# Mixture-of-experts loop: low weight halves ahead of the last block's weighting, two half-width accumulators with a scatter each, weights packed by partition

**Profile.** One profiled execution on the slowest core, in us unless ns is written; L12 is line 12 of the kernel. 1 busy time (PEld: TensorE's weight loads), 2 busy tenths in 40 slices (PEclk: granted clock), 3 DMA queues, 4 the chain that ended last, 5 costly groups with the idle time before them and its releaser, 6 DMA issues.

```text
span 1518.7 us, 22694 instructions
## 1 busy us (share of the span) xinstructions
PE 1388.8 (91%) x7589; PEld 1034.3 (68%) x7590; DVE 873.3 (58%) x1635; ACT 532.7 (35%) x1017; POOL 471.3 (31%) x586
## 2 busy tenths in 40 slices
PE   4999987999999989999999899999999999999950
PEld 1546554766777766444435788898988989989950
DVE  5279786677576783254348455445455454454446
ACT  0300235777777767121120233223233223232212
POOL 1000259323242322234400233333333333333327
PEclk9999997999999999999999999999999999999985
DMA  9844310000000011611243699959799798884453
GB/s 321 297 139 139 111 32 0 1 1 1 0 1 28 3 40 49 222 42 42 78 181 121 230 347 344 277 131 294 201 344 287 214 291 226 250 257 102 97 149 155
DMA packets 133221, 229.49 MB, mean 151 GB/s; under 512 B 6285, under 2 KB 100870, under 8 KB 133126
## 3 DMA queue, kind: packets, MB, share of 16 engines
q1 hardware_dynamic: 117302, 170.67, 32.3%
q0 software_dynamic: 15872, 58.20, 16.3%
HBM read 187.96 MB, written 42.47 MB: 152 GB/s over the span
## 4 chain that ended last, share of the span: by engine, by line
PE 55%; DMA 22%; DVE 10%; ACT 4%; issue 4%; POOL 3%; DVEq 1%; SPq 1%; POOLq 0%; ACTq 0%
DMA acc_rows<-arena,id_out 20%; PE psum L700 9%; PE psum L591 6%; PE psum L711 4%; PE psum L615 4%; PE psum L1189 4%; PE psum L1206 3%; PE psum L1382 2%; PE psum L1342 2%; PE psum L1366 2%; PE psum L1385 2%; PE psum L1367 2%; PE psum L1368 2%; PE psum L1383 2%; DVE arena L972 2%
## 5 line engine op out<-in xcount | busy, mean ns | idle before, releaser
L700 PEld LDWEIGHTS psum<-arena 128*128 128x128 f32 x2560 | 292.2, 193 | 12.6 <-issue 9.1
L700 PE MATMUL psum<-arena 128*128 128x128 f32 x2560 | 295.5, 277 | 4.7 <-issue 3.0
L972 DVE SCALAR_TENSOR_TENSOR arena<-psum,w_now,gates 128x512 f32<-128x512 f32 x108 | 76.1, 746 | 189.3 <-DMA acc_rows<-arena,id_out 169.7
L711 PE MATMUL psum<-parts 128*128 128x512 f32 x648 | 163.5, 401 | 15.3 <-DVE parts L965 15.3
L763 ACT ACTIVATE arena<-psum 128x128 f32<-128x128 f32 x108 | 30.0, 278 | 350.7 <-PE psum L700 350.7
L711 PEld LDWEIGHTS psum<-parts 128*128 128x128 f32 x648 | 118.7, 190 | 42.0 <-DVE parts L965 18.9
L1521 ACT ACTIVATE arena<-psum 128x512 f32<-128x512 f32 x160 | 95.6, 597 | 81.2 <-PE psum L1368 77.5
L1053 POOL DMA_INDIRECT acc_rows<-arena,id_out x54 | 107.4, 1988 | 27.2 <-issue 27.2
L591 PE MATMUL psum<-arena 128*128 128x512 f32 x256 | 112.8, 600 | 1.5 <-DVE arena L1787 1.5
L1946 POOL TENSOR_TENSOR prob_parts<-arena,prob_parts 128x512 fp32r<-128x512 f32 x43 | 60.6, 1410 | 158.9 <-ACT prob_parts L1523 158.9
L743 ACT ACTIVATE arena<-psum,mod 128x128 f32<-128x128 f32 x220 | 82.9, 457 | 59.7 <-PE psum L681 59.7
(11 more groups left out here) (287 smaller groups left out, 2391.7 us busy)
## 6 DMA issues: line engine op xcount, KB each, us to landing
arena<-in_exp_wg SPq DMA_DIRECT2D x24, 1024.0 KB, 9.0
arena<-in_exp_wu SPq DMA_DIRECT2D x24, 1024.0 KB, 12.5
arena<-in_exp_wd SPq DMA_DIRECT2D x24, 1024.0 KB, 15.5
arena<-in_ada_w SPq DMA_DIRECT2D x19, 1024.0 KB, 5.2
arena_b<-in_exp_wg SPq DMA_DIRECT2D x8, 1024.0 KB, 9.1
arena_b<-in_exp_wu SPq DMA_DIRECT2D x8, 1024.0 KB, 13.0
arena_b<-in_exp_wd SPq DMA_DIRECT2D x8, 1024.0 KB, 16.2
arena_b<-in_ada_w SPq DMA_DIRECT2D x5, 1024.0 KB, 12.4
```

Source lines behind the costliest of these rows:

```text
L700: mm = nc.tensor.matmul(bank(f, P, m * P), w[:, k, f * P:(f + 1) * P], xeT[:, k, :], start=k == 0, stop=k == KD - 1)
L711: mm = nc.tensor.matmul(bank(4 + h), a[:, k, :], w[:, k, HALVES[h]], start=k == 0 and term == 0, stop=k == 1 and term == 2)
L972: ins = stt(ye[:, HALVES[h]], bank(4 + h), w_now[:, 0:1], gates[:, 1, HALVES[h]], ALU.mult, ALU.mult)
```

**Old kernel.**

| what | value |
|---|---|
| time, median of 3 | 1516.96 us (1511.53 to 1519.34) |
| the profiled execution's own time | 1520.69 us |
| its span | 1518.7 us |
| granted TensorE clock, mean | 0.972 of full speed |
| busy over the span: TensorE / VectorE / ScalarE / GpSimd | 91% / 58% / 35% / 31% |
| first and last L972 (two per block) | 864.5 us, 1465.4 us |
| TensorE busy, 900 to 1450 us, by six windows | 532.5 us of 550, clock 1.00 |
| DMA share of its 16 engines, 900 to 1400 us, by windows of 100 us | 0.92, 0.79, 0.92, 0.91, 0.72 |
| gather L1021, median from issue to landing | 7.3 us |
| scatter L1053, median from issue to landing | 9.8 us |
| DMA packets / bytes | 133221 / 229.49 MB |
| of them under 2 KB | 100870 |

**Task.**

```python
def _swiglu(t, wg, wu, wd):
    return (jax.nn.silu(t @ wg) * (t @ wu)) @ wd

def _moe(h, router_w, router_bias, exp_wg, exp_wu, exp_wd, sh_wg, sh_wu, sh_wd):
    ...
    gates = jnp.einsum('tk,tke->te', w, jax.nn.one_hot(eidx, N_EXPERTS)).astype(t.dtype)

    def add_expert(acc, xs):
        g_e, wg_e, wu_e, wd_e = xs
        return acc + g_e[:, None] * _swiglu(t, wg_e, wu_e, wd_e), None

    out, _ = lax.scan(add_expert, _swiglu(t, sh_wg, sh_wu, sh_wd),
                      (gates.T, exp_wg, exp_wu, exp_wd))
...
        zl = _post_norm(zl, _moe(_modulate(zl, mod_l[3], mod_l[4]), *moe_p),
                        mod_l[5], ln2_g[l], ln2_b[l])
```

**Patch.** The two weightings of a block (one per 512 columns) move from the end of its own turn of VectorE's loop to the start of the next, so at a change of expert the subtraction for the low weight halves comes before them. The accumulator becomes two tensors of 512 columns each; each has its own scatter, semaphore and row numbers, and the weighting of a half waits for the scatter of that half alone. The first weighting of all is of a block with weight 0. GpSimd's fill of the spare accumulator rows ahead of the first gather is four DMAs in place of one. The accumulator is written and read back in two DMAs a tile. The host lays gate, up and down weights out so that each partition's 8 KB of each is contiguous.

```diff
-        acc_dram = nc.dram_tensor("acc_rows", [SEQ + P, D], F32, kind="Internal").ap()
+        acc_dram = [nc.dram_tensor(f"acc_rows{h}", [SEQ + P, D // 2], F32, kind="Internal").ap() for h in range(2)]
...
             def expert(e, slot, which=(0, 1, 2)):
                 for n in which:
-                    dst, src = ((wg[slot], exp_wg), (wu[slot], exp_wu), (wd[slot], exp_wd))[n]
-                    sp.dma_start(dst, src[e].rearrange("(k p) f -> p k f", p=P)).then_inc(weights_in[slot], 16)
+                    dst, piece = cut(slots[slot] + 2048 * n, 2048), slice(2048 * n, 2048 * (n + 1))
+                    sp.dma_start(dst, exp_w[e][:, piece]).then_inc(weights_in[slot], 16)
...
-                sp.dma_start(acc_dram[t * P:(t + 1) * P, :], z1[:, t, :]).then_inc(acc_out, 16)
+                for h in range(2):
+                    sp.dma_start(acc_dram[h][t * P:(t + 1) * P, :], z1[:, t, HALVES[h]]).then_inc(acc_out, 16)
...
-            sp.wait_ge(scattered, total * 16 + 16)
+            for h in range(2):
+                sp.wait_ge(scattered[h], total * 16 + 32)
             for t in range(LT):
-                sp.dma_start(z1[:, t, :], acc_dram[t * P:(t + 1) * P, :]).then_inc(acc_in[t], 16)
+                for h in range(2):
+                    sp.dma_start(z1[:, t, HALVES[h]], acc_dram[h][t * P:(t + 1) * P, :]).then_inc(acc_in[t], 16)
...
-            V.memset(w_now[:, :], 0.0).then_inc(y_ready, 1)
+
+            def weigh(n):
+
+                V.tensor_copy(w_now[:, :], wts[:, bass.ds(n, 1)]).then_inc(w_ready, 1)
+                dve.wait_ge(edown, n + 1)
+                dve.wait_ge(w_ready, n + 1)
+                for h in range(2):
+                    dve.wait_ge(scattered[h], n * 16 + 16)
+                    stt(ye[:, HALVES[h]], bank(4 + h), w_now[:, 0:1], gates[:, 1, HALVES[h]], ALU.mult, ALU.mult)\
+                        .then_inc(y_ready[h], 1)
+
+            total = dve.value_load(nb_tab[0:1, 2 * E:2 * E + 1], min_val=1, max_val=BLOCKS)
             with dve.Fori(0, E // 4) as g:
                 for s in range(4):
...
                         ins = tt(wd_lo[:, k, :], wd[slot][:, k, :], wd_hi[:, k, :].bitcast(F32), ALU.subtract)
                     ins.then_inc(wlo_ready, 1)
                     with dve.Fori(0, n) as j:
-                        dve.wait_ge(y_ready, first + j + 1)
-                        V.tensor_copy(w_now[:, :], wts[:, bass.ds(first + j, 1)]).then_inc(w_ready, 1)
+                        weigh(first + j)
+                        dve.wait_ge(y_ready[1], first + j + 1)
                         for f in range(2):
...
                         keep_rows()
-                        dve.wait_ge(edown, first + j + 2)
-                        dve.wait_ge(scattered, (first + j) * 16 + 16)
-                        dve.wait_ge(w_ready, first + j + 1)
-                        for h in range(2):
-                            ins = stt(ye[:, HALVES[h]], bank(4 + h), w_now[:, 0:1], gates[:, 1, HALVES[h]], ALU.mult, ALU.mult)
-                        ins.then_inc(y_ready, 1)
-
+            weigh(total)
...
-            nc.gpsimd.dma_start(acc_dram[SEQ:SEQ + P, :], zero_rows).then_inc(scattered, 16)
+            for h in range(2):
+                for r in range(2):
+                    nc.gpsimd.dma_start(acc_dram[h][SEQ + 64 * r:SEQ + 64 * (r + 1), :], zero_rows[0:64, HALVES[h]])\
+                        .then_inc(scattered[h], 16)
...
                 fetch()
-                pool.wait_ge(scattered, b * 16 + 16)
-                nc.gpsimd.tensor_copy(id_out[:, :], ids[:, bass.ds(b, 1)]).then_inc(id_step, 1)
-                pool.wait_ge(id_step, b * 2 + 4)
-                pool.wait_ge(y_ready, b + 2)
-                carry(1)
-                nc.gpsimd.indirect_dma_start(
-                    out=acc_dram, out_offset=bass.IndirectOffsetOnAxis(ap=id_out[:, 0:1], axis=0),
-                    in_=ye, in_offset=None, compute_op=ALU.add).then_inc(scattered, 16)
+                for h in range(2):
+                    pool.wait_ge(scattered[h], b * 16 + 32)
+                    carry(1 + 2 * h)
+                    nc.gpsimd.tensor_copy(id_out[h][:, :], ids[:, bass.ds(b, 1)]).then_inc(id_out_step[h], 1)
+                    pool.wait_ge(id_out_step[h], b + 1)
+                    pool.wait_ge(y_ready[h], b + 2)
+                    carry(2 + 2 * h)
+                    nc.gpsimd.indirect_dma_start(
+                        out=acc_dram[h], out_offset=bass.IndirectOffsetOnAxis(ap=id_out[h][:, 0:1], axis=0),
+                        in_=ye[:, HALVES[h]], in_offset=None, compute_op=ALU.add).then_inc(scattered[h], 16)
...
+    up = [arrays.pop(n).reshape(E, KD, P, FE).transpose(0, 2, 1, 3).reshape(E, P, KD * FE) for n in ("exp_wg", "exp_wu")]
+    down = arrays.pop("exp_wd").reshape(E, 2, P, D).transpose(0, 2, 1, 3).reshape(E, P, 2 * D)
+    arrays["exp_w"] = np.ascontiguousarray(np.concatenate(up + [down], axis=2))
```

More of the change, by code:

```diff
@@ L218, in build @@
           pool_scale, conv_dw, conv_b, conv_ln_g, conv_ln_b, conv_pw, w_out, ln1_g, ln1_b,
-          router_w, router_bias, exp_wg, exp_wu, exp_wd, sh_wg, sh_wu, sh_wd, ln2_g, ln2_b,
+          router_w, router_bias, exp_w, sh_wg, sh_wu, sh_wd, ln2_g, ln2_b,
           const, zero_rows, out):
@@ L356, in build @@
         wts = sb("wts", [P, BLOCKS + LT])
-        id_in, id_out, w_now = sb("id_in", [P, 1], I32), sb("id_out", [P, 1], I32), sb("w_now", [P, 1])
+        id_in, w_now = sb("id_in", [P, 1], I32), sb("w_now", [P, 1])
+        id_out = [sb(f"id_out{h}", [P, 1], I32) for h in range(2)]
         rw = sb("rw", [P, KD, E])
@@ L379, in build @@
         bdiag = sb("bdiag", [P, 2, P])
-        mark = sb("mark", [P, 2])
+        mark = sb("mark", [P, 5])
         shift5 = sb("shift5", [P, LT])
@@ L499, in build @@
         gathered, xT_done, xT_act, xT_dve = (sem(n) for n in ("gathered", "xT_done", "xT_act", "xT_dve"))
-        eup_done, esil, ehm, edown, y_ready, scattered, w_ready = (
-            sem(n) for n in ("eup_done", "esil", "ehm", "edown", "y_ready", "scattered", "w_ready"))
+        eup_done, esil, ehm, edown, w_ready = (
+            sem(n) for n in ("eup_done", "esil", "ehm", "edown", "w_ready"))
+        y_ready, scattered = [sem("y_ready0"), sem("y_ready1")], [sem("scattered0"), sem("scattered1")]
         id_step = sem("id_step")
+        id_out_step = [sem("id_out_step0"), sem("id_out_step1")]
         whi_ready, wlo_ready, hm_step = sem("whi_ready"), sem("wlo_ready"), sem("hm_step")
@@ L517, in stage3_loads @@
             sp.dma_start(zn_dram[SEQ:SEQ + P, :], zero_rows).then_inc(fills_in, 16)
-            sp.dma_start(acc_dram[SEQ:SEQ + P, :], zero_rows).then_inc(fills_in, 16)
+            for h in range(2):
+                sp.dma_start(acc_dram[h][SEQ:SEQ + P, :], zero_rows[:, HALVES[h]]).then_inc(fills_in, 16)
             def when_filled(name):
@@ L749, in stage3_scalar @@
             keep_rows()
-            act.wait_ge(acc_out, 16 * LT)
+            act.wait_ge(acc_out, 32 * LT)
             with act.Fori(0, E // 4) as g:
@@ L931, in stage3_vector @@
             then(ts(ids[:, :], bank(7, NB), -1.0, cst[:, C_SPARE:C_SPARE + 1], ALU.mult, ALU.add))
-            V.tensor_copy(wts[:, 0:NB], bank(7, NB, NB)).then_inc(ids_ready, 1)
+            V.memset(wts[:, 0:1], 0.0)
+            V.tensor_copy(wts[:, 1:NB + 1], bank(7, NB, NB)).then_inc(ids_ready, 1)
             start_sums(1, 2)
@@ L944, in stage3_vector @@
             keep_rows()
-            dve.wait_ge(acc_out, 16 * LT)
-            V.memset(w_now[:, :], 0.0).then_inc(y_ready, 1)
+            dve.wait_ge(acc_out, 32 * LT)
+            def weigh(n):
[7 more added lines that the diff above has]
+            total = dve.value_load(nb_tab[0:1, 2 * E:2 * E + 1], min_val=1, max_val=BLOCKS)
             with dve.Fori(0, E // 4) as g:
@@ L978, in stage3_vector @@
                 if i < LT:
-                    dve.wait_ge(acc_in[i], 16)
+                    dve.wait_ge(acc_in[i], 32)
                     if i >= 1:
@@ L1013, in stage3_gpsimd @@
             nc.gpsimd.tensor_copy(exact[:, P:2 * P], ones_t[:, :]).then_inc(exact_ready, 1)
-            pool.wait_ge(fills_in, 32)
+            pool.wait_ge(fills_in, 48)
             def carry(n):
@@ L1038, in stage3_gpsimd @@
             fetch()
-            pool.wait_ge(acc_out, 16 * LT)
+            pool.wait_ge(acc_out, 32 * LT)
             with pool.Fori(0, total) as b:
@@ L1044, in stage3_gpsimd @@
                 nc.gpsimd.tensor_copy(id_in[:, :], ids[:, bass.ds(b + 2, 1)]).then_inc(id_step, 1)
-                pool.wait_ge(id_step, b * 2 + 3)
+                pool.wait_ge(id_step, b + 3)
                 carry(0)
                 fetch()
-                pool.wait_ge(scattered, b * 16 + 16)
-                nc.gpsimd.tensor_copy(id_out[:, :], ids[:, bass.ds(b, 1)]).then_inc(id_step, 1)
-                pool.wait_ge(id_step, b * 2 + 4)
-                pool.wait_ge(y_ready, b + 2)
-                carry(1)
```

(6 more changed lines are left out.)

**Effect.** The edit cost 0.71% of the run time.

The changed kernel takes 1529.91 us, the median of 7, beside 1517.87 us for the kernel before (7 runs): ratio 1.0071, 95% interval 1.0046 to 1.0096. It is slower by 0.7%, where 0.7% faster was forecast (1506 us, in a range of 1494 to 1521). The execution that was profiled took 1535.81 us, 6 us above the median, so its trace shows somewhat more of the loss than the medians do.

The account below looks back on a forecast made before the run. TensorE was taken to set the pace in the expert loop. From 1517 us, 14 us of its waits were subtracted and 3 us added for start and end, giving 1506 us, range 1494 to 1521.

Parts of the forecast that it names:

- TensorE sets the pace in the loop and its waits are the price: Expert loop: TensorE sets the pace, and its waits from 850 us on add to only some 22 us.
- Low weight halves ahead of the wait for the scatter take away the wait for the activations: VectorE at expert changes: L954 before the scatter wait takes 2.36 us out of the row behind it; 13 of 15.3 us gone.
- this saving reaches the end: Whole kernel: the waits removed in the loop come off the total time in full, 14 us from 1517.
- Half scatters are shorter, and that helps: Scatters in the loop: each column half waits only for its own, smaller scatter; no size of its own given.
- Longer weight pieces on the same engines are a help: Expert weight loads: packing turns 1 KB pieces into longer ones on the same DMA engines; no size of its own given.
- The rival of the forecast: At 32 expert changes, late weighting and two scatters delay the gather, 0.8 us each: 26 us, 1532 us; slower by over 0.5%: 0.17.
- Start and end: Three more zero fills ahead of the first gather cost 2.5 us; the second half's later but shorter scatter at the end, 0.5 us.

**Why the prediction was wrong.**

**The main cause.** The forecast was 1506 us, the kernel took 1529.91. In the loop TensorE waits 22.7 us for gathered rows, ten times and up to 3.2 us, where it waited 1.0 us before, and behind most of these waits it runs at a lower clock. The gathers are late because expert weights in contiguous pieces of 8 KB hold up a queue that now has two half scatters close ahead of a gather. With the pieces cut to 2 KB, and VectorE's order, the two accumulators and the bytes left alone, the waits were 0.3 us and the kernel took 1498.42 us. It takes all three parts of the change to lose: with only the order undone the kernel took 1515.42 us, with only the split undone 1507.84 us, with only the packing undone 1500.30 us.

- **TensorE sets the pace in the loop and its waits are the price: right.** Between the changed kernel and the one with 2 KB pieces the loop differs by 37.4 us (627.5 and 590.0). The rows of TensorE from 855 us on give 38.0 us: 22.4 us less waiting for gathers, 10.8 us less for the same 648 down products, 2.4 us less for the turns, and 2.4 us in the rest.
- **Low weight halves ahead of the wait for the scatter take away the wait for the activations, 13 of 15.3 us: right in the mechanism, and more than right in the size.** It fell to nothing.
- **That this saving reaches the end: wrong when taken alone.** With the new order alone 15.3 us of activation waits went, 14.3 us of gather waits came, and the time fell by 4.6 us. The rows of a block are turned before its down products, and products that start late give the next gather more time. Between 912 and 960 us TensorE left a gather 9.3 to 10.5 us in the kernel before, and it landed in 8.8 to 9.4; with the new order alone it left 8.7 to 8.9 us, and the gather, now 2.3 us behind the scatter, landed in 9.6 to 9.9. Subtracting a wait took it for granted that nothing stood close behind it.
- **Half scatters are shorter, and that helps: right, with the old weight layout.** They landed 7.5 us after their issue in the median, whole ones 9.0 us, and brought 13.1 us on top of the order (1513.42 to 1500.30 us). With 8 KB pieces they cost 22.1 us in the same order (1507.84 to 1529.91 us).
- **Longer weight pieces on the same engines are a help: this is the step that failed.** It held alone: the packing by itself gave 1511.08 us, ratio 0.9929 to 0.9967. On top of the order and the split it cost 29.6 us (1500.30 to 1529.91). The prediction counted the load that larger pieces save and not whom they hold up. From the issue of the gather with the longest wait on, two half scatters and the gather, 1.05 MB, took 11.4 us beside 8 KB pieces and at most 8.3 us beside 2 KB ones. TensorE gave this gather 8.2 us, so three microseconds decide. The load that larger pieces save shows in the typical transfer and the hold-up in the slowest: with the packing by itself the median gather landed after 5.9 us instead of 7.3, the longest after 10.5 instead of 9.8.
- **The rival of the forecast, gathers late at expert changes because GpSimd issues two scatters first: the right place, the wrong cause.** Its time, 1532 us, is near the measured one by luck: it reckoned with 0.8 us at each of 32 expert changes, and the trace has ten waits of 1.4 to 3.2 us and a lower clock. GpSimd issues the gather 2.2 us behind the second scatter both in the changed kernel and with the old weight layout; at the same place TensorE waited 3.22 us in the first and not at all in the second, and in the whole loop 22.7 and 3.4 us. The second issue and its marks are not what costs. With the order undone and all else kept, the gather waits were 8.5 us and the time 1515.42 us: the late weighting puts the scatters next to the gather, which makes it worse.
- **The clock was left out of the sum.** The granted clock is 1.00 in the loop of the kernel before (mean of 860 to 1455 us) and of the one with 2 KB pieces (to 1360 us). In the changed one it is 0.98: after a wait of 3.22 us twelve products took 4.34 us instead of 2.98. The same came behind eight of its ten waits, those of 1.93 us and more (3.58 to 4.60 us), and behind neither of the two of 1.4 us; with the order alone, 17 waits of up to 1.2 us left the products at 3.0 us, and with the order undone four waits of 1.7 to 2.1 us did too. The kernel before had one such case, 4.47 us behind a wait of 2.09 us. Over the loop the same 648 down products cost 172.4 us instead of 161.6. So, beside the kernel with 2 KB pieces, 22 us of waits cost some 13 us more at the lower level.
- **Start and end: small, and partly other than said.** Four fills instead of one kept GpSimd 2.35 us instead of 0.83 ahead of the first gather, 1.5 us against the 2.5 forecast; the wait for that gather grew by 0.7 us. The end after the last down product became 2.4 us shorter, against 0.5 us longer.

How the engines part their time between the queues no row shows directly. The Trainium skill, page "DMA: Bandwidth & Descriptors", section on queues, rings and completion order, says that each DMA engine goes round the queues with work "at *packet* granularity: it drains a whole packet (≈9-17 descriptors typical, spec ceiling ≤64)" from one before it switches. By that rule a turn of the weights' queue gets longer with the size of a descriptor, and each scatter or gather may wait for one such turn. The direction agrees: in half a microsecond in which both queues had work, 20 weight pieces of 8 KB and 14 of the other queue passed, with 27.2% of the engines left for the latter; with 2 KB pieces 32 and 32 passed, with 70.4%. How many pieces a turn has no row shows. (A "packet" of the profile's page is one piece, not the packet of that rule.)

A rival is that the larger pieces come in a denser burst. Around the gather with the longest wait SyncE issues the three weight loads of an expert within 1.55 us with 8 KB pieces and within 4.21 us with 2 KB ones. But the last four of the ten waits (1184, 1231, 1310 and 1369 us, 7.6 us together) follow loads issued within 1.38 to 1.56 us, and in the kernel with 2 KB pieces the same loads were issued within 1.49 to 1.66 us, and TensorE waited for none of these gathers. So the loss does not need a denser burst.

What stays open: why the packing helps with one scatter a block and hurts with two. That a half scatter's pieces are twice as many, each with a piece of the weights to wait for, would explain it, but this is argued, not measured: neither 2 KB pieces with one scatter nor the split with the old order and the old weights were run. The order of the pieces in HBM changed together with their size.

**What to carry to other kernels.**

Before making a bulk stream's pieces larger, look which short, latency-bound transfers share its engines, and how many microseconds they have to spare; here 8 KB pieces gained 0.5% in one kernel and cost 2% in a neighbour of it. When a wait is removed from the engine that sets the pace, look for the transfer that was hidden behind it and take its slack into the sum. Compare the slowest of those transfers, not their median: with the larger pieces the median got shorter, and the engine waited only for the slowest. Price a new wait of 2 us or more on TensorE at more than its length where the clock falls behind it: here that added more than half as much again, while waits of up to 1.5 us cost only themselves.

**What the runs showed of the hardware.**

- The size of the contiguous pieces of a load, 8 KB or 2 KB at the same bytes and the same number of DMAs, moved the time by 31.5 us of 1530, through other transfers' latency and not its own: the loads with 2 KB pieces landed later themselves (13.6 us in the median instead of 9.7), and the kernel was faster.
- Fewer pieces are issued faster: three weight DMAs of 1 MB took SyncE 1.37 to 1.65 us in the loop with 8 KB pieces, and 1.49 to 12.73 us with 2 KB ones.
- Halving an accumulating scatter by columns takes only about a quarter off its latency in the quiet last part of the loop: about 6.2 us for 4 KB rows, about 4.8 us for each half.
- Larger pieces of a neighbouring load shortened the typical transfer and lengthened the slowest: with the packing by itself gathers went from 7.3 (longest 9.8) to 5.9 us (longest 10.5), accumulating scatters from 9.8 (longest 11.8) to 8.1 us (longest 12.5).
